# Moving the loads and splits at the start, the join of the two expert stages, and the order of the last blocks in a decoder-block kernel

### Which function is being tuned?

```python
ada = cond @ w_ada[l] + b_ada[l]                    # cond = silu(c), w_ada 1024 x 6144
sh1, sc1, g1, sh2, sc2, g2 = jnp.split(ada[:, None, :], N_ADA, axis=-1)
h = rms_norm(x, norm_mix_gain[l]) * (1.0 + sc1) + sh1
x = x + g1 * hybrid_mixer(h, positions, w_in[l], ...)
h = rms_norm(x, norm_ffn_gain[l]) * (1.0 + sc2) + sh2
x = x + g2 * peer_ffn(h, w_peer_q[l], ...)
return rms_norm(x, final_norm_gain)

# peer_ffn, per block of 128 tokens, 8 heads x 16 of 16384 experts per token:
ug = expert_u[eidx]
act = jax.nn.gelu(jnp.einsum('thkd,td->thk', ug, hb))
vg = expert_v[eidx]
return jnp.einsum('thk,thkd->td', wts * act, vg)
```

### What was edited?

At the start x is loaded block by block with a semaphore for each block; weight unit 0 is loaded between the first and the last four adaLN loads, and units 1 and 2 only when seven adaLN sums are made. The transposes of x go ahead of those of the small columns, ScalarE splits weight unit 0 ahead of them, and VectorE instead of GpSimd makes its low part.

At the join the routes and activations of the first V tiles are loaded four tiles sooner, GpSimd issues the gathers of the first four V rows six tiles before the end of the U tiles, and V tile 0 is made block by block, where only blocks 1 and 2 wait for the dots and the last activations. ScalarE puts the splits of the first weights and the dots ahead of its last U step, VectorE the first two V tiles ahead of the coefficients. The low parts of V tiles are counted on a semaphore of their own.

At the end VectorE adds 19 rows within the last 16 V tiles (two or one per tile), so that the rows end with tile 124, and begins block 3 in tile 125. TensorE makes the last two V tiles block by block and signals each block; the blocks are finished in the order 3, 0, 1, 2.

```diff
@@ block.sync
-            for a in range(KD - 1):
+            for a in range(KD):
                 ada_first(a)
-            weight_unit(0)
-            ada_first(KD - 1)
+                if a == KD // 2 - 1:
+                    weight_unit(0)
+            sp.wait_ge(ada_used, KD - 1)
             for u in range(1, SLOTS):
                 weight_unit(u)
...
-                if n == TILES - RAW:
+                if n == TILES - 2 * RAW:
                     for side in range(2):
                         sp.wait_ge(stage_written[side], 16 * PIECES * HALVES // 2)
                     for j in range(RAW):
                         load_weighted(0, j, first=True)
             for slot in range(2):
                 sp.wait_ge(acts_written[slot], 16 * TILES // 2)
             sp.wait_ge(dots_done, 1)
...
             with sp.Fori(1, TILES // RAW) as four:
                 for j in range(RAW):
                     load_weighted(four, j)
-                    load_tile(v_view, four * RAW + j, j, four * RAW + (TILES + j))
+                    sp.wait_ge(value_low_made, four * RAW + (j - RAW + 1))
+                    load_tile(v_view, four * RAW + j, j, 0, first=True)
             out_v = out[0].rearrange("(b p) d -> p b d", p=P)
-            for b in range(NB):
-                sp.wait_ge(out_ready, b + 1)
+            for n, b in enumerate([ND] + list(range(ND))):
+                sp.wait_ge(out_ready, n + 1)
                 sp.dma_start(out_v[:, b], out_buf[:, b]).then_inc(out_written, 16)
@@ block.gpsimd
-            for u in range(UNITS):
+            pool.wait_ge(w_low, 1)
+            for u in range(1, UNITS):
                 low_part(u)
...
-            with pool.Fori(0, TILES // RAW) as two:
+            for n in range(LAST + 2, TILES):
+                tile_low_part(n, n % RAW)
+                if n == TILES - 6:
+                    for buf in range(2):
+                        v_round(buf, buf, 0)
+            with pool.Fori(1, TILES // RAW) as two:
                 for buf in range(2):
                     v_round(two * 2 + buf, buf, two)
@@ block.scalar
-            act.dma_start(x_in, x[0].rearrange("(b p) d -> p b d", p=P)).then_inc(x_loaded, 16)
+            for b in range(NB):
+                act.dma_start(x_in[:, b], x[0, b * P:(b + 1) * P]).then_inc(x_loaded[b], 16)
...
+            weight_high(0)
+            for n in range(2 * NB):
+                job_is_ready(act, "xT", n)
+                act.activation(block_half(xT, n), job_bank("xT", n).rearrange("p (a b) -> p a b", a=HU),
+                               ACT.Copy).then_inc(job_freed("xT", n), 1)
...
-            with act.Fori((W_TILE + HALVES * HG) // RAW, TILES // RAW) as four:
+            with act.Fori((W_TILE + HALVES * HG) // RAW, TILES // RAW - 1) as four:
                 for j in range(RAW):
                     tile_step(four, j)
+            for j in range(RAW - 1):
+                tile_step(TILES // RAW - 1, j)
...
             for slot in range(2):
                 weighted_split(slot, slot)
             act.wait_ge(dots_done, 1)
             act.activation(dots, dots_kept, ACT.Gelu_apprx_tanh).then_inc(dots_gelu, 1)
+            tile_step(TILES // RAW - 1, RAW - 1)
@@ block.tensor
-            def value_tile(m, slot, first=False, last=False):
+            def value_tile(m, slot, first=False, last=False, blocks=range(ND)):
 
                 pe.wait_ge(wt_low, m + 1)
-                pe.wait_ge(tile_low, m + (TILES + 1))
-                for b in range(ND):
+                pe.wait_ge(value_low_made, m + 1)
+                for b in blocks:
+                    if first and b:
+                        pe.wait_ge(dots_gelu, 1)
+                        pe.wait_ge(acts_ready, TILES - 2 + b)
...
-                mm.then_inc(tile_used, 1)
-
-            pe.wait_ge(acts_ready, TILES)
+                mm.then_inc(block_summed if last else tile_used, 1)
+
...
-            value_tile(TILES - 2, 0)
-            value_tile(TILES - 1, 1, last=True)
+            value_tile(TILES - 2, 0, blocks=range(2))
+            value_tile(TILES - 1, 1, last=True, blocks=range(1))
+            value_tile(TILES - 1, 1, last=True, blocks=range(1, 2))
+            value_tile(TILES - 2, 0, blocks=range(2, ND))
+            value_tile(TILES - 1, 1, last=True, blocks=range(2, ND))
@@ block.vector
             for j in range(4, KD):
                 ada_sum(j)
+            dve.wait_ge(w_high, 1)
+            dve.tensor_tensor(w_lo[:, 0], w_raw[:, 0], w_hi[:, 0].bitcast(F32), ALU.subtract).then_inc(w_low, 1)
...
-            for j in range(RAW):
+            for j in range(2):
                 weighted_tile(0, j)
-            with dve.Fori(1, TILES // RAW - 1) as four:
+            dve.wait_ge(dots_gelu, 1)
+            st.do(dve.tensor_tensor(coef, coef, dots, ALU.mult))
+
+            dve.memset(yacc, 0.0).then_inc(glu_zero, 1)
+            dve.wait_ge(glu_zero, 2)
+
+            for j in range(2, RAW):
+                weighted_tile(0, j)
+            with dve.Fori(1, TILES // RAW - 4) as four:
                 for j in range(RAW):
                     weighted_tile(four, j)
...
+            row_at = TILES - 4 * RAW - 3
+            for m in range(TILES - 4 * RAW, TILES):
+                value_low(m, m % RAW)
+                weighted_low(m, m % 2)
+                if m + 2 < TILES:
+                    weigh(m + 2, (m + 2) % RAW, (m + 2) // RAW)
+                for n in range(row_at, min(row_at + 2 - m % 2, TILES)):
+                    add_row(n // RAW, n % RAW)
+                    row_at = n + 1
+                if m == TILES - 3:
+                    assert row_at == TILES
+                    dve.wait_ge(g_free[NG + 1], U_USES[1] + TILES // RAW)
+                    add_experts(0, order[0])
             dve.wait_ge(row_in, 48)
-            order = list(range(ND)) + [ND]
-            add_experts(0, order[0])
+            finish(0)
             for n in range(1, NB):
+                dve.wait_ge(block_summed, n)
                 add_experts(n, order[n])
-                last_variance(n - 1, order[n - 1])
-                write_block(n - 1, order[n - 1])
-            last_variance(NB - 1, order[-1])
-            write_block(NB - 1, order[-1])
+                if n > 1:
+                    finish(n - 1)
+            finish(NB - 1)
```

More of the change, by code:

```diff
@@ L270, in block_program @@
         h2_kept, yacc = last_banks, last_banks
-        tab_in, c_in, x_loaded, b_ada_in, pos_in = (sem(n) for n in ("tab_in", "c_in", "x_loaded", "b_ada_in", "pos_in"))
+        tab_in, c_in, b_ada_in, pos_in = (sem(n) for n in ("tab_in", "c_in", "b_ada_in", "pos_in"))
+        x_loaded = [sem(f"x_loaded{b}") for b in range(NB)]
         cols_in, sub_in, row_in, x_again = (sem(n) for n in ("cols_in", "sub_in", "row_in", "x_again"))
@@ L303, in block_program @@
         tile_high, tile_low, tile_used = sem("tile_high"), sem("tile_low"), sem("tile_used")
+        value_low_made = sem("value_low_made")
         acts_ready = sem("acts_ready")
@@ L311, in block_program @@
         out_ready, out_written = sem("out_ready"), sem("out_written")
-        jobs = [("cols", 0), ("cols", 1), ("sub", 0)] + [("xT", i) for i in range(2 * NB)] + [("ada_cols", i) for i in range(2)]
+        block_summed = sem("block_summed")
+        jobs = [("xT", i) for i in range(2 * NB)] + [("cols", 0), ("cols", 1), ("sub", 0)] + [("ada_cols", i) for i in range(2)]
         JOB_BANK = {job: n % 4 for n, job in enumerate(jobs)}
@@ L577, in _ @@
             u_round(G_BODY, 0, G_BODY // 2, LAST, 0, slots=G_REST)
-            for n in range(LAST + 2, TILES):
-                tile_low_part(n, n % RAW)
             def v_round(r, buf, two):
@@ L608, in _ @@
             act.dma_start(ada_acc2[0:1, :], b_ada[:, 2 * D:6 * D]).then_inc(b_ada_in, 16)
-            act.wait_ge(x_loaded, 16)
             for b in range(NB):
+                act.wait_ge(x_loaded[b], 16)
                 if b:
@@ L619, in _, with weight_high, block_half @@
             square_root(1, n_s[:, 0:NB], n_v[:, 0:NB])
+            def weight_high(u):
+                act.wait_ge(w_loaded[u % SLOTS], 16 * (u // SLOTS + 1))
+                act.activation(w_hi[:, u % SLOTS], w_raw[:, u % SLOTS], ACT.Copy).then_inc(w_high, 1)
+            def block_half(dst, n):
+                b, half = divmod(n, 2)
+                return dst[:, HU * half:HU * half + HU, b * P:(b + 1) * P]
+            weight_high(0)
[3 more added lines that the diff above has]
+                               ACT.Copy).then_inc(job_freed("xT", n), 1)
             for i in range(2):
@@ L627, in _ @@
                            ACT.Copy).then_inc(job_freed("sub", 0), 1)
-            def weight_high(u):
-                act.wait_ge(w_loaded[u % SLOTS], 16 * (u // SLOTS + 1))
-                act.activation(w_hi[:, u % SLOTS], w_raw[:, u % SLOTS], ACT.Copy).then_inc(w_high, 1)
-            def block_half(dst, n):
-                b, half = divmod(n, 2)
```

(26 more changed lines are left out.)

### What did one profiled run look like?

How to read it: one execution, slowest core, us unless ns; L and a number is a source line. 1 busy time by engine, 2 the same in 40 slices (tenths; PEclk the granted TensorE clock), 3 DMA queues, 4 the chain that set the end, 5 groups by cost and what they waited for, 6 DMA issues and landing times.

```text
span 1831.4 us, 27647 instructions
## 1 busy us (share of the span) xinstructions
PE 1726.6 (94%) x8723; PEld 1524.7 (83%) x8723; DVE 1437.7 (79%) x2485; ACT 641.6 (35%) x882; POOL 911.8 (50%) x555
## 2 busy tenths in 40 slices
PE   2999999989869999999999999998999999999994
PEld 2787888768758899999999999998788888888883
DVE  5889999537553958999689999950788888888888
ACT  3333233342232243333434444433333333333332
POOL 1443445532333257777766666665344444444441
PEclk9999999989979999999999999999999999999997
DMA  8762322212212267878879999998999999999993
GB/s 339 270 238 82 114 92 92 69 52 79 112 46 85 89 195 254 288 242 263 284 247 326 340 336 346 339 345 272 318 353 352 352 352 361 355 344 358 356 354 133
DMA packets 314624, 449.93 MB, mean 246 GB/s; under 512 B 16296, under 2 KB 229544, under 8 KB 313549
## 3 DMA queue, kind: packets, MB, share of 16 engines
q1 hardware_dynamic: 276560, 311.48, 49.6%
q0 software_dynamic: 36864, 134.23, 21.1%
q10 hardware_dynamic: 1150, 3.61, 0.5%
HBM read 396.83 MB, written 52.43 MB: 245 GB/s over the span
## 4 chain that ended last, share of the span: by engine, by line
PE 47%; DVE 2%; DMA 1%; ACT 0%; issue 0%; POOL 0%; SPq 0%; DVEq 0%; ACTq 0%
PE ps L880 14%; PE ps L881 14%; PE ps L882 14%; PE ps L1055 5%; DMA tile_raw<-in_peer_uT 1%; DMA tile_raw<-in_peer_v 0%; DVE out_buf L1620 0%; DVE ps L1569 0%; DVE out_buf L1607 0%; DVE x L1609 0%; POOL tile_lo L526 0%; DVE hot L1497 0%; ACT tile_hi L797 0%; DVE tile_lo L1574 0%; DVE pairsT L1486 0%
## 5 line engine op out<-in xcount | busy, mean ns | idle before, releaser
L797 ACT ACTIVATE tile_hi<-tile_raw 128x1024 fp32r<-128x1024 f32 x256 | 271.3, 1060 | 708.3 <-PE ps L882 699.8
L526 POOL TENSOR_TENSOR tile_lo<-tile_raw,tile_hi 128x1024 fp32r<-128x1024 f32 x128 | 306.7, 2397 | 194.5 <-ACT tile_hi L797 194.2
L498 POOL TENSOR_TENSOR w_lo<-w_raw,w_hi 128x2048 fp32r<-128x2048 f32 x44 | 204.2, 4642 | 383.3 <-ACT w_hi L632 383.3
L533 POOL DMA_INDIRECT gathered<-in_peer_v,expert_v x128 | 220.6, 1723 | 280.5 <-DVE ps L1569 237.3
L880 PE MATMUL ps<-hT_hi,tile_hi 128*128 128x384 f32 x1024 | 348.3, 340 | 5.8 <-POOL tile_lo L526 4.8
L882 PE MATMUL ps<-hT_hi,tile_lo 128*128 128x384 f32 x1024 | 343.2, 335 | 0.0
L881 PE MATMUL ps<-hT_lo,tile_hi 128*128 128x384 f32 x1024 | 343.0, 335 | 0.0
L880 PE MATMUL ps<-tile_hi,wt_hi 128*128 128x512 f32 x768 | 299.7, 390 | 6.0 <-DVE wt_lo L1550 6.0
L881 PE MATMUL ps<-tile_lo,wt_hi 128*128 128x512 f32 x768 | 299.5, 390 | 0.0
L882 PE MATMUL ps<-tile_hi,wt_lo 128*128 128x512 f32 x768 | 299.3, 390 | 0.0
L1574 DVE TENSOR_TENSOR tile_lo<-tile_raw,tile_hi 128x1024 fp32r<-128x1024 f32 x128 | 156.9, 1226 | 68.0 <-ACT tile_hi L797 68.0
(11 more groups left out here) (221 smaller groups left out, 2811.3 us busy)
## 6 DMA issues: line engine op xcount, KB each, us to landing
tile_raw<-in_peer_uT SPq DMA_DIRECT2D x128, 512.0 KB, 5.4
tile_raw<-in_peer_v SPq DMA_DIRECT2D x128, 512.0 KB, 7.5
w_raw<-in_w_in SPq DMA_DIRECT2D x28, 1024.0 KB, 5.2
acts_dram<-acts SPq DMA_DIRECT2D x128, 192.0 KB, 3.7
routes_dram<-stage SPq DMA_DIRECT2D x48, 512.0 KB, 7.0
acts_in<-acts_dram SPq DMA_DIRECT2D x128, 192.0 KB, 7.0
routes_in<-routes_dram SPq DMA_DIRECT2D x64, 384.0 KB, 7.2
ada_q<-in_w_ada SPq DMA_DIRECT2D x32, 512.0 KB, 7.9
```

The costliest lines, as they stand in the source:

```text
L498: pool.tensor_tensor(w_lo[:, u % SLOTS], w_raw[:, u % SLOTS], w_hi[:, u % SLOTS].bitcast(F32), ALU.subtract).then_inc(w_low, 1)
L526: pool.tensor_tensor(by_k(tile_lo[:, raw % 2]), tile_raw[raw], by_k(tile_hi[:, raw % 2].bitcast(F32)), ALU.subtract).then_inc(tile_low, 1)
L533: pool.indirect_dma_start(out=gathered[slot], out_offset=None, in_=table, in_offset=bass.IndirectOffsetOnAxis(ap=index, axis=0)).then_inc( ...
L797: act.activation(by_k(tile_hi[:, raw % 2]), tile_raw[raw], ACT.Copy).then_inc(tile_high, 1)
```

### How fast was the old version?

| what | value |
|---|---|
| median of 3 runs | 1833.23 us |
| profiled execution, its own time | 1833.22 us |
| its span in the trace | 1831.4 us |
| TensorE busy | 1726.6 us (94% of the span) |
| VectorE busy | 1437.7 us (79%) |
| GpSimd, ScalarE busy | 911.8 us, 641.6 us |
| DMA in the V stage (last quarter of the span) | 9 tenths busy, 344 to 361 GB/s |
| 0 to 42 us: TensorE busy, DMA share | 6.70 us, 0.88 |
| one V tile in the steady part, TensorE | 18 matmuls 0.23 us apart, 4.08 us |
| one V tile, VectorE: L1574, L1550, L1544, L1569 | 1.23, 0.55, 0.56, 1.28 us, then 0.49 us idle |
| w_lo on GpSimd (L498), w_hi on ScalarE (L632), mean | 4.64 us, 1.92 us |

### Did it help?

The edit saved 0.92% of the run time.

The changed kernel takes 1816.84 us (median of 4 runs, 1815.95 to 1817.35) against 1833.28 us (4 runs); the ratio is 0.9908, with a 95% interval of 0.9897 to 0.992. It gains 16.4 us, less than the 22.5 us of the forecast, and the time is inside its range. The profiled execution took 1816.67 us, its span is 1814.9 us.

What follows compares the result with a forecast made beforehand. TensorE, busy 94% of the span, was taken to bound the kernel; start 7.5, V begin 6 and end 9 us sum to 22.5 us saved, giving 1811 us, range 1806 to 1820 us.

Steps and rivals of the forecast that it cites:

- the three places: Start, begin of the V tiles and end: the only places where TensorE's idle time or work after it can be won, 22.5 us.
- start 7.5 us forecast: Before the first weight matmul: it comes at about 42 instead of 50.16 us, 8 us saved, of which 7.5 are counted.
- join 6 us: Where V begins: stall and low-clock matmuls cost 7.6 us; 6 us counted as won, since V tile 4's load still waits.
- end 9 us: Behind TensorE's end: VectorE needs about 11.3 us instead of 21, 9.8 saved, less 0.8 in the last 16 tiles: 9.
- sums 4 to 7 then end at about 37 us: At the start: with weight units issued later, adaLN sums 4 to 7 end at 27.4 + 4 x 2.4 = 37 us.
- The other half: At the start: sc_col held VectorE 3.86 us, as long as GpSimd's w_lo; VectorE now makes that w_lo, in 2.3 us.
- V tile 0 can follow the last U tile at once: Where V begins: block 0 follows the last tile at once, against 5.97 us standing and eight low-clock matmuls, 7.6 us.
- The loss that the forecast did name: Where V begins: V tile 4's load stays behind the last acts write's wait, tile wanted 8 us earlier; 6 us counted.
- The rival of the forecast: In V: changed order of loads and gathers stretches 128 tiles by 0.2 us, 25.6 us, ending at 1836; slower 0.02.
- instead of 0.8: Last 16 V tiles: VectorE has 4.23 us of work per 4.08 us tile, so 0.8 us is taken off the end.
- instead of 11.3: At the end: VectorE's work remaining after TensorE falls from 21 us to about 11.3 us, 9.8 us saved.
- block 3 was not finished ahead of block 0: At the end: rows and block 3 are finished ahead, blocks 0 and 1 overlap the last matmuls; part of 9.8 us saved.

### Why was the prediction partly right?

It was right that the kernel becomes faster by about one per cent, and that idle time at the three places and the work behind TensorE is what can be won. The measured 16.4 us are another sum than the forecast one: start 7.5 us forecast, 1.0 us measured; a place at 360 us not forecast, 9.3 us; join 6 us, about 1; end 9 us, 4.8. The three forecast places gave 6.8 us of their 22.5. Without the fourth the kernel would have taken about 1826 us, outside the range of 1806 to 1820 us, so that the time fell inside it is luck.

The main cause of the gain is a meeting of two engines at 360 us that the change does not touch. In the kernel before, GpSimd's low part of a weight unit (4.74 us) began 0.19 us before VectorE's seventh of eight products of the convolution norm; that product took 5.09 us and the next 2.88 instead of 0.69 each, ScalarE's chain behind them came 7.4 us late, and TensorE lost 9.3 us: 6.4 us in a longer wait and the rest at the low clock that followed. The change moved VectorE 1.0 us and GpSimd's instruction 0.5 us forward, and all eight products took 0.69 us. Two runs show it: with the start of the change taken back alone the kernel took 1826.39 us, the long product was back, while the first weight matmul was only 0.17 us later; and the kernel before with one wait added, that holds GpSimd's instruction until the products are made, took 1824.38 us against 1833.33, with all eight products at 0.69 us. The Trainium skill (GPSIMD Engine Reference, "Specifications") says that GpSimd shares its SBUF interfaces with VectorE, with contention when VectorE has two SBUF inputs, which these products have; the 5.09 us agree. What decides which of the two is held stays open. Nothing in the forecast looked at what a shift of a microsecond does to such pairs further on.

The start: the step that failed is that, with two weight loads issued later, "sums 4 to 7 then end at about 37 us" (the last four of the eight adaLN sums). It took the wait for the eighth adaLN load as the price of the two weight units that share the DMA engines. But they stand behind that load in the same queue, and issuing them at 39.60 us only, as the change does, brought it no sooner: the eighth sum began at 40.33 us, 0.9 us later than before. From 32.5 to 40 us the DMA engines moved some 25 GB/s, one engine's share of sixteen, and the load landed when that was done. With the load of the 31 taps cut into 16 and 15 rows the sums ran from 27.11 to 36.8 us, as the forecast had them, the first weight matmul came at 43.73 instead of 49.58 us, and the kernel took 1812.17 us. The other half, that VectorE's small step for the scale columns (sc_col) no longer stands beside GpSimd's w_lo, held: 0.17 us instead of 3.86, in which it had ended together with w_lo at 48.0 us. But the adaLN transposes on TensorE took 6.99 instead of 4.48 us: the granted clock was 0.50 over them, where it had been 0.81, and TensorE had been idle for 4.05 us before them instead of 1.14.

The join of the U and V stages: that V tile 0 can follow the last U tile at once, worth 7.6 us with the low clock, held: TensorE gained 7.8 us there. The term of 6 us was mis-sized because the early gathers themselves were not priced. Four gathers and two index copies took GpSimd 6.6 us between the low parts of two U tiles, TensorE stood 4.23 us and ran 15 matmuls at the low clock, 6.8 us in all. The loss that the forecast did name, loads of V tile 4 behind the wait for the last write of the activations, was there and hidden behind that stall: with the gathers put behind the U tiles TensorE stood 3.61 us at V tile 3 and the kernel took 1814.9 us (not clearly less than 1816.84); with those loads issued ahead of the wait as well it took 1811.3 us and TensorE had no wait in the whole stretch. The rival of the forecast, that the new order stretches every V tile by 0.2 us, did not come: the lead was 11.5 us at 1304 and at 1742 us.

The end: the mechanism was right, and the term was mis-sized: 9 us forecast, 4.8 measured. TensorE lost 1.7 us of its lead in the V tiles instead of 0.8: 1.0 us by VectorE's 8.37 us of work for a pair of tiles that TensorE makes in 8.16 us (with the extra V rows spread over 32 tiles this loss was gone, and the kernel took 1813.99 us), and most of the rest at the last tile, which TensorE reaches a block sooner in the new order of blocks and where it waits for VectorE. VectorE ended 13.2 us behind TensorE instead of 11.3, since block 3 was not finished ahead of block 0, as the forecast had assumed, but in its time: VectorE took block 0 up at 1795.39 us, 1.8 us after it was summed, and 1.27 us of that was a wait for ScalarE's table load. The span then ended 4.1 us behind VectorE's last instruction, where it had been 3.0. That 1 us is not the new order of blocks by itself: with the rows spread, and with the start taken back, the same end took 3.0 us; what sets it stays open.

### What carries over to other kernels?

When a transfer is waited for, look whether all DMA engines work up to its landing or only one, before reckoning with bytes or with the order of loads: here a load of 31 rows (124 KB) held back loads of 1 MB on another queue by 5.9 us, until it was cut in two. A gain measured after a change may come from two engines that meet differently far behind it; compare the starts of the same instructions through both traces, and hold such a pair apart with a wait rather than leave it to chance. Work put early on an engine that feeds the bound one is paid at that place, and when it is taken away the next wait behind it shows.

### What was not expected of the hardware?

VectorE's 128 x 512 product with two SBUF inputs took 0.69 us alone and 5.09 us when it began 0.19 us behind GpSimd's 128 x 2048 subtraction, practically that instruction's whole length. In the changed kernel a product that began 0.28 us behind the same subtraction took 0.69 us, and the subtraction took 5.46 us instead of 4.74. In both cases the product ahead was still running when the subtraction began, so the starts do not tell which of the two is held.

After a stop of TensorE of 4.23 us in the changed kernel its matmuls ran for another 5.0 us at half the granted clock; after one of 3.61 us at V tile 3, with the first gathers behind the U tiles, for 5.9 us. Without a stop the first V tile ran at the full clock, 0.23 us a matmul.
